# Prompt tiles of an expert layer: rows of two tables fetched one by one or as pairs, and a pair's weight on another engine

## The chip, the cores and the metric

One core of a Trainium2 chip runs the whole kernel. The metric is the device time of one execution in microseconds. The kernel before took 2439.59 us, the median of 3 runs (2439.34 to 2439.66).

## The reference

Two layers of a streaming encoder, on 256 prompt tokens and on 128 sample tokens (8 streams of 16). A layer has a mixing half (pooling, gated MLP, differential attention, and their projections) and a PEER half, which concerns us: a token picks 128 of 16384 experts, and each expert is a row of `u_tab` and a row of `v_tab`, 1024 floats each.

```python
def block(args):
    hx, ei, gt = args
    a = jnp.einsum('tkd,td->tk', u_tab[ei], hx)
    w = gt * jax.nn.gelu(a, approximate=False)
    return jnp.einsum('tk,tkd->td', w, v_tab[ei])
```

The chosen rows are different for every token, so they are gathered from memory: 6 tiles of 128 tokens, 128 experts each, 4 KB for u and 4 KB for v.

## The kernel before, in words

The two tables lie side by side in memory (`uv`), so that one gather can fetch u alone, v alone, or both as a pair of 8 KB. A gather fetches one expert's row for each of the 128 tokens of a tile. Tiles 0 and 3 are the sample's in layers 0 and 1; tiles 1, 2 and 4, 5 are the prompt's.

`ORDER` (from line 107) is the list of gathers in the order in which POOL issues them; an entry is `u`, `v` or `f` (a pair), and its place in the list is its position. The ring holds 18 rows or 9 pairs (`NR`, `SLOT`). Tiles 4 and 5 are fetched as pairs (`FUSED`); tiles 0 to 3 as single rows, all u of a tile before its v, with the u of the next tile mixed between the v of one tile (`HEAD`, `LAG`, `mixed`).

A single u row is multiplied with the token and summed on VectorE (`dot`, L847). When all 128 are there, ScalarE makes one Gelu of the tile (`gelu`, L548), VectorE multiplies by the gates (`weights`, L862), and the weights are turned and spread into `Wd`. Four v rows at a time are then weighed and added in PSUM by PE (`batch`, L1333). For a pair, VectorE makes the dot (L847), ScalarE the Gelu of one column (`gelu_one`, L556), VectorE a 128x128 diagonal of weight times gate (`diagonal`, L857; `NDG` = 3 of them), and PE multiplies the v half of the pair with it (`weigh_one`, L1318). Diagonal and product of a pair stand one position later in the programs than its dot. After a tile, ScalarE copies the sum out of PSUM (`outputs`), PE turns it (`turn_outputs`, L1341), and VectorE adds it to the residual (`y_residual`, L874); `Y_BANK`, `YT_BANK` and `Y_FREE` say in which PSUM banks and what must be free first.

Everything else of a layer is a `front(n)`: norm, 18 z steps (`T_Z`, L1376), attention, 8 output steps (`T_OUT`, L1516, L1053, L1054), a second norm, 16 query steps (`T_PQ`, L1544, scores L1533, top-k L1065) and the choice of experts (`experts`, which writes the gather indices `eU` and the gates). Fronts 0 and 2 are the sample's in layers 0 and 1, fronts 1 and 3 the prompt's; a prompt front chooses experts for two tiles, the second of them during the first one's gathers. Each engine has its own program, and each program calls `tick(n, k)` ahead of step k of front n:

```python
def tick_at(n, k):
    a, b = SPAN[n]
    last = T_EXP + 8
    if k >= last:
        t = T0[n] + 1
        return b + LEAD + (FIRST_OF[t] - LEAD - b - LEAD) * (k + 1 - last) // 8
    cost = FIRST if n == 1 else COST[:last]
    return a + (b - a) * sum(cost[:k + 1]) // sum(cost)
```

A tick first does the engine's share of all positions below the returned one (`gathers`), then goes on with the step. So the spans in `SPAN` and the costs in `COST` and `FIRST` set beside which gathers a front runs. Before, front 1 lies on positions 0 to 209, front 2 on 385 to 728 (u of tile 2, v of tiles 1 and 2), and front 3 on 795 to 1000 (u and v of tile 3). The weights of a front come on SP's queue into a ring of four (`wring`), each chunk once the one four before it has been used.

Of the kernel before, what the change touches and what calls it, by code (L numbers as in the profile page):

```python
# [83 lines left out]
NBATCH = P // 4  # L84
LAG = 16
HEAD = 104


def rows(kind, t, a, b):
    return [(kind, t * P + i) for i in range(a, b)]  # L90


def mixed(x, y):
    return [e for pair in zip(x, y) for e in pair]


FUSED = (4, 5)
TURNED = tuple(t for t in range(TILES) if t not in FUSED)
TI = {t: i for i, t in enumerate(TURNED)}
FI = {t: i for i, t in enumerate(FUSED)}  # L100
NDG = 3

ORDER = []
for _l in range(DEPTH):
    _t = 3 * _l
    if _l:
# [3 lines left out]
    ORDER += rows("u", _t, 0, P) + rows("v", _t, 0, HEAD) + mixed(rows("v", _t, HEAD, P), rows("u", _t + 1, 0, P - HEAD))  # L110
    ORDER += rows("u", _t + 1, P - HEAD, P) + rows("u", _t + 2, 0, LAG) + mixed(rows("u", _t + 2, LAG, P), rows("v", _t + 1, 0, P - LAG))
    ORDER += rows("v", _t + 1, P - LAG, P)
    ORDER += rows("v", _t + 2, 0, HEAD) + mixed(rows("v", _t + 2, HEAD, P), rows("u", _t + 3, 0, P - HEAD))
END = len(ORDER)
# [5 lines left out]
OUT_AT = {AT["f" if t in FUSED else "v", t * P + P - 1] + 1: t for t in range(TILES)}  # L120
RES_AT = {p + (3 if t < TILES - 1 else 0): t for p, t in OUT_AT.items()}
RES_OF = {t: p for p, t in RES_AT.items()}
Y_BANK = (2, 2, 2, 2, 4, 2)
YT_BANK = (2, 2, 2, 2, 6, 6)
Y_FREE = (None, None, None, None, None, 3)

# [54 lines left out]
def build(nc, a, o):  # L181

    ctx = ExitStack()
    with ctx:
# [105 lines left out]
        def sem(name):  # L290
            return ctx.enter_context(nc.semaphore(name))
# [28 lines left out]
        f_gelu, f_diag, f_pe = sem("f_gelu"), sem("f_diag"), sem("f_pe")  # L320
        v_pe, y_ev, y_pe, y_add = sem("v_pe"), sem("y_ev"), sem("y_pe"), sem("y_add")

# [164 lines left out]
        def _(act):  # L487
# [12 lines left out]
            act.preload_act_table_set(LOG_EXP)  # L500
            act.wait_ge(line_pe, 1)
# [44 lines left out]
            def gelu(t):  # L546
                act.wait_ge(u_dot, (t + 1) * P)
                act.activation(adot[t % 3][:], adot[t % 3][:], ACT.Gelu).then_inc(gelu_done, 1)  # L548
                if t < T0[UNITS - 1]:
                    act.preload_act_table_set(LOG_EXP)  # L550
# [42 lines left out]
            def front(n):  # L593
# [16 lines left out]
                for u in range(ZN):  # L610
# [167 lines left out]
        def _(dve):  # L778
# [84 lines left out]

            def y_residual(t):

                dve.wait_ge(y_pe, t + 1)
                m = mods[t // 3]
                row = 5 * KD
                x = xg[int(t % 3 > 0)]
                if t % 3:  # L870
                    cols = slice((t % 3 - 1) * P, (t % 3) * P)
                    for k in range(KD):
                        src = ps[:, YT_BANK[t] + k // 4, k % 4 * P:(k % 4 + 1) * P]
                        ins = stt(x[:, k, cols], src, m[:, row + k, 0:1], x[:, k, cols], ALU.mult, ALU.add)  # L874
                    step(ins, y_add)
                    return
                y = ysb[0].rearrange("p (k b s) -> p k b s", k=KD, b=NB)
                src = ps[:, 2:4, :].rearrange("p v (k b s) -> p (v k) b s", k=4, b=NB)
                step(tt(y, src, m[:, row:row + KD, 1:C9].unsqueeze(3).broadcast_to([P, KD, NB, NS]), ALU.mult), chain)
                step(tt(x[:].rearrange("p k n -> p (k n)"), x[:].rearrange("p k n -> p (k n)"), ysb[0], ALU.add), y_add)  # L880

# [314 lines left out]
        def _(pe):  # L1196
# [54 lines left out]
            def gathers(to):  # L1251
                for p in range(at_[0], to):
                    if TOK_AT.get(p, 0) in FUSED:
                        tokens(TOK_AT[p])
                    if p and ORDER[p - 1][0] == "f":
                        weigh_one(p - 1)
                    if p in OUT_AT:
                        turn_outputs(OUT_AT[p])
                    if p in WT_AT:
                        turn_weights(WT_AT[p])  # L1260
                    if TOK_AT.get(p, 0) and TOK_AT[p] not in FUSED:
# [46 lines left out]
            def weigh_one(p):  # L1308
# [27 lines left out]

            def turn_outputs(t):

                pe.wait_ge(y_ev, t + 1)
                for k in range(KD):  # L1340
                    ins = nc.tensor.transpose(ps[:, YT_BANK[t] + k // 4, k % 4 * P:(k % 4 + 1) * P], ysb[int(t % 3 > 0)][:, k * P:(k + 1) * P], idn)  # L1341
                ins.then_inc(y_pe, 1)
# [332 lines left out]
```

## Time and profile before

| | us |
|---|---|
| median of 3 runs | 2439.59 |
| the profiled execution | 2438.66 |
| its span, first to last instruction | 2436.8 |
| PE busy (matmuls) | 1570.5 (64%) |
| VectorE busy | 1450.4 (60%) |
| POOL busy | 1253.8 (51%) |
| ScalarE busy | 264.1 (11%) |

969.17 MB are moved, 398 GB/s over the span; mean granted TensorE clock 0.831. PE's busy time is that of pipelined matmuls; the granted clock has two levels, 0.5 (1.2 GHz) and 1.0 (2.4 GHz), and a mean over a stretch lies between. The profiled execution is 0.9 us under the median.

### The profile page before, as it was taken

How to read it: one execution, taken by the hardware profiler on the slowest of the kernel's cores; microseconds unless marked ns; L12 is line 12 of the kernel's file. 1: busy time of each engine (PE TensorE's matmuls, PEld its weight loads, DVE VectorE, ACT ScalarE, POOL GpSimd, SP SyncE). 2: the span in 40 equal slices, each digit the busy share in tenths (PEclk: the TensorE clock that was granted, in tenths of full speed). 3: DMA queues.
4: the chain of work that ended last, by engine and by line, in shares of the span. 5: the costliest groups of instructions: out<-in, count | busy, mean ns of one | idle time of the engine just before them, and what ended most of it. 6: DMA issues, size and time to landing. Idle time of an engine off the chain costs nothing.

```text
span 2436.8 us, 22449 instructions
## 1 busy us (share of the span) xinstructions
PE 1570.5 (64%) x7578; PEld 845.9 (35%) x7578; DVE 1450.4 (60%) x3496; ACT 264.1 (11%) x815; POOL 1253.8 (51%) x1345
## 2 busy tenths in 40 slices
PE   4888676695300166455665377399677777777776
PEld 2656564452000143123331056266222223322222
DVE  1225999736499945545351488915556668655655
ACT  1111211210000010100100021211000001000000
POOL 2111556666777666566567675645743333333331
PEclk8979887897655587577778688699789998999999
DMA  9998999999999999999999999999999999999997
GB/s 377 374 379 292 354 409 397 409 409 409 409 409 409 369 395 408 409 409 410 409 409 409 409 409 409 400 348 409 376 419 420 420 420 398 420 419 420 420 420 308
DMA packets 223145, 969.17 MB, mean 398 GB/s; under 512 B 25684, under 2 KB 26708, under 8 KB 183864
## 3 DMA queue, kind: packets, MB, share of 16 engines
q0 software_dynamic: 191104, 850.51, 87.0%
q1 hardware_dynamic: 31920, 117.22, 12.5%
q8 instruction: 62, 1.02, 0.2%
q14 instruction: 51, 0.42, 0.0%
q10 hardware_dynamic: 8, 0.01, 0.0%
HBM read 962.38 MB, written 5.27 MB: 397 GB/s over the span
## 4 chain that ended last, share of the span: by engine, by line
PE 33%; DMA 30%; DVE 22%; POOL 7%; issue 6%; ACT 1%; SPq 1%; DVEq 0%; POOLq 0%; ACTq 0%
DMA ring<-in_uv,eV 13%; PE ps L1318 13%; DVE ring L847 12%; DMA pair<-in_uv,eU 8%; PE ps L1333 6%; PE ps L1544 6%; POOL ring L484 5%; DMA ring<-in_uv,eU 5%; DMA wring<-in_win 2%; DVE dg L857 2%; PE ps L1516 2%; POOL ring L479 1%; PE ps L1376 1%; DMA wring<-in_wpq 1%; PE ps L1217 1%
## 5 line engine op out<-in xcount | busy, mean ns | idle before, releaser
L847 DVE CUSTOM_DVE_ANT_0 ring<-ring,ps 128x1024 f32<-128x1024 f32 x512 | 600.9, 1218 | 289.5 <-DMA ring<-in_uv,eU 196.5
L484 POOL DMA_INDIRECT ring<-in_uv,eV x512 | 490.3, 958 | 320.5 <-PE ps L1333 179.3
L479 POOL DMA_INDIRECT ring<-in_uv,eU x512 | 488.1, 953 | 251.0 <-DVE adot L847 115.2
L1318 PE MATMUL ps<-pair,dg 128*128 128x512 f32 x1024 | 497.7, 614 | 142.5 <-DVE dg L857 142.2
L1333 PE MATMUL ps<-ring,Wd 128*32 128x512 f32 x2048 | 341.5, 802 | 333.0 <-DMA ring<-in_uv,eV 328.6
L847 DVE CUSTOM_DVE_ANT_0 pair<-pair,ps 128x1024 f32<-128x1024 f32 x256 | 312.3, 1220 | 258.7 <-DMA pair<-in_uv,eU 223.9
L475 POOL DMA_INDIRECT pair<-in_uv,eU x256 | 242.7, 948 | 396.5 <-PE ps L1318 384.2
L1318 PEld LDWEIGHTS ps<-pair,dg 128*128 128x128 f32 x1024 | 178.2, 191 | 460.1 <-issue 459.6
L1333 PEld LDWEIGHTS ps<-ring,Wd 128*32 128x32 f32 x2048 | 72.2, 132 | 531.8 <-issue 527.8
L1544 PE MATMUL ps<-h,wring 128*128 128x128 f32 (+1 forms) x1024 | 196.3, 349 | 22.6 <-ACT h L589 16.0
L1544 PEld LDWEIGHTS ps<-h,wring 128*128 128x128 f32 x1024 | 165.6, 204 | 81.9 <-issue 59.8
L1376 PE MATMUL ps<-h,wring 128*128 128x128 f32 (+1 forms) x768 | 143.4, 348 | 30.0 <-DMA wring<-in_win 11.3
L1376 PEld LDWEIGHTS ps<-h,wring 128*128 128x128 f32 x768 | 126.7, 206 | 53.6 <-issue 34.1
L1065 DVE MAX8 sv<-sc 128x8 f32<-128x128 f32 x160 | 40.6, 287 | 174.0 <-ACT sc L491 172.2
L556 ACT ACTIVATE adot<-adot 128x1 f32<-128x1 f32 x256 | 51.8, 203 | 630.6 <-DVE adot L847 630.6
L457 POOL DMA_DIRECT2D wada<-in_wada x42 | 22.5, 536 | 184.0 <-PE ps L1217 184.0
L1516 PE MATMUL ps<-h,wring 128*128 128x128 f32 (+1 forms) x512 | 97.1, 347 | 16.5 <-ACT rs L495 10.8
L1516 PEld LDWEIGHTS ps<-h,wring 128*128 128x128 f32 x512 | 81.5, 200 | 46.0 <-issue 14.3
L857 DVE TENSOR_SCALAR dg<-cst,adot,gate 128x128 f32<-128x128 f32 x256 | 88.3, 345 | 4.2 <-ACT adot L556 2.2
L1296 PE MATMUL ps<-cst,eF 128*128 128x128 f32 x4 | 1.8, 438 | 126.4 <-DVE eU L1180 126.4
L1380 PEld LDWEIGHTS ps<-wring,h 128*128 128x128 f32 x576 | 68.0, 197 | 9.3 <-issue 8.2
L1380 PE MATMUL ps<-wring,h 128*128 128x128 f32 x576 | 69.2, 281 | 0.7 <-ACT vtok L491 0.7
(214 smaller groups left out, 1177.2 us busy)
## 6 DMA issues: line engine op xcount, KB each, us to landing
wada<-in_wada POOLq DMA_DIRECT2D x42, 1024.0 KB, 10.1
wring<-in_win SPq DMA_DIRECT2D x72, 512.0 KB, 7.0
wring<-in_wpq SPq DMA_DIRECT2D x64, 576.0 KB, 7.6
wring<-in_wout SPq DMA_DIRECT2D x32, 512.0 KB, 6.9
ring<-in_uv,eU POOLq DMA_INDIRECT x512, 13.2
ring<-in_uv,eV POOLq DMA_INDIRECT x512, 13.3
wada<-in_wada SPq DMA_DIRECT2D x6, 1024.0 KB, 13.8
wring<-in_ckT SPq DMA_DIRECT2D x8, 512.0 KB, 6.8
```

The costliest lines, as they stand in the source:

```text
L475: g.indirect_dma_start(pair[SLOT[p] // 2][:], None, a["uv"], bass.IndirectOffsetOnAxis(ap=eU[t % 3][:, i:i + 1], axis=0)).then_inc(ld_r[SL ...
L479: g.indirect_dma_start(ring[SLOT[p]][:], None, one_row, bass.IndirectOffsetOnAxis(ap=eU[t % 3][:, i:i + 1], axis=0)).then_inc(ld_r[SLOT[p] ...
L484: g.indirect_dma_start(ring[SLOT[p]][:], None, one_row, bass.IndirectOffsetOnAxis(ap=eV[t % 3][:, tok:tok + 1], axis=0)).then_inc(ld_r[SLO ...
L556: act.activation(one, one, ACT.Gelu).then_inc(f_gelu, 1)
L847: nc.vector.tensor_tensor_reduce(row, row, ps[:, 0:2, :].rearrange("p b d -> p (b d)"), 1.0, 0.0, ALU.mult, ALU.add, adot[t % 3][:, k:k + ...
L857: ts(dg[f % NDG][:], cst[:, C_ID:C_ID + P], adot[t % 3][:, i:i + 1], gate[t % 3][:, i:i + 1], ALU.mult, ALU.mult).then_inc(f_diag, 1)
L1318: ins = mm(ps[:, Y_BANK[t] + half, :], dg[f % NDG][:], pair[SLOT[p] // 2][:, D + half * 512:D + (half + 1) * 512], start=(i == 0), stop=(i ...
L1333: ins = mm(ps[QUAD * q:QUAD * q + QUAD, 2 + half, :], Wd[:, QUAD * q + c, :], ring[SLOT[at4[q]]][:, half * 512:(half + 1) * 512], start=(c ...
L1376: ins = mm(ps[:, 4 + u % 2, 0:N], weight("z", u, k), h[:, k, :], start=(k == 0), stop=(k == KD - 1))
L1380: ins = mm(ps[:, 4 + u % 2, i * P:(i + 1) * P], h[:, k, i * P:(i + 1) * P], weight("z", u, k), start=(k == 0), stop=(k == KD - 1))
L1516: ins = mm(ps[:, 4 + c % 2, 0:N], weight("out", c, k), h[:, k, :], start=(k == 0), stop=(k == KD - 1))
L1544: ins = mm(ps[:, 4 + u % 2, 0:N], weight("pq", u, k), h[:, k, :], start=(k == 0), stop=(k == KD - 1))
```

## The change

Tiles 1 and 2 are fetched as pairs too, and nothing is mixed any more: the tiles come one after another, tile 0 and tile 3 with all u and then all v. There are now 1024 positions: 0 to 255 tile 0, 256 to 383 tile 1, 384 to 511 tile 2, 512 to 767 tile 3, then tiles 4 and 5. Front 1 lies on positions 0 to 232, front 2 on 368 to 496, front 3 on 516 to 744.

A pair's weight is made on ScalarE alone: Gelu of the column, then a copy of it scaled by the gate, then a copy of the identity scaled by it (`weigh_diagonal`). VectorE's `diagonal` goes. ScalarE's diagonal and PE's product stand at the pair's own position, no longer one later. Because Gelu and Ln or Exp need different function tables, `log_exp` loads the Ln and Exp table ahead of each use if a Gelu came since. Tiles 0 and 1 turn and add their output in two halves through bank 7 (`HALVED`, `y_half`), and the next tile's first product waits for the copy out of PSUM instead of the residual.

```diff
-FUSED = (4, 5)
+FUSED = (1, 2, 4, 5)
...
-for _l in range(DEPTH):
-    _t = 3 * _l
-    if _l:
-        ORDER += rows("u", _t, P - HEAD, P) + rows("v", _t, 0, P) + rows("f", _t + 1, 0, P) + rows("f", _t + 2, 0, P)
-        continue
...
+for _t in range(TILES):
+    ORDER += rows("f", _t, 0, P) if _t in FUSED else rows("u", _t, 0, P) + rows("v", _t, 0, P)
...
+HALVED = (0, 1)
...
-YT_BANK = (2, 2, 2, 2, 6, 6)
-Y_FREE = (None, None, None, None, None, 3)
+YT_BANK = (7, 7, 2, 2, 6, 6)
+Y_FREE = (None, None, None, 2, None, 3)
...
-SPAN = ((0, 0), (0, FIRST_OF[T0[1]] - LEAD), (AT["u", 2 * P] + 1, AT["v", 2 * P] + HEAD - 16), (RES_OF[2] + 1, FIRST_OF[T0[3]] - LEAD))
+SPAN = ((0, 0), (0, FIRST_OF[T0[1]] - LEAD), (FIRST_OF[2] - 16, FIRST_OF[3] - 16), (RES_OF[2] + 1, FIRST_OF[T0[3]] - LEAD))
...
             def rsqrt(dst, src, size, taken):
 
+                log_exp()
                 step(act.activation(dst, src, ACT.Ln, bias=cst[:, C_EPS:C_EPS + 1], scale=1.0 / size), taken)
                 return act.activation(dst, dst, ACT.Exp, scale=-0.5)
 
+            held = [None]
+
+            def log_exp():
+                if held[0] != LOG_EXP:
+                    act.preload_act_table_set(LOG_EXP)
+                held[0] = LOG_EXP
...
                     if p < END and ORDER[p][0] == "f":
-                        gelu_one(ORDER[p][1])
+                        weigh_diagonal(ORDER[p][1])
...
-            def gelu_one(m):
-
+            def weigh_diagonal(m):
+
+                t, i = m // P, m % P
+                f = FI[t] * P + i
                 act.wait_ge(u_dot, m + 1)
-                one = adot[m // P % 3][:, m % P:m % P + 1]
-                act.activation(one, one, ACT.Gelu).then_inc(f_gelu, 1)
+                one = adot[t % 3][:, i:i + 1]
+                step(act.activation(one, one, ACT.Gelu), f_gelu)
+                held[0] = None
+                if i == 0:
+                    act.wait_ge(sel_done, t + 1)
+                step(copy(one, one, scale=gate[t % 3][:, i:i + 1]), f_gelu)
+                if f >= NDG:
+                    act.wait_ge(f_pe, f - NDG + 1)
+                copy(dg[f % NDG][:], cst[:, C_ID:C_ID + P], scale=one).then_inc(f_diag, 1)
...
-                    if p and ORDER[p - 1][0] == "f":
-                        diagonal(ORDER[p - 1][1])
                     if p in RES_AT:
-                        y_residual(RES_AT[p])
+                        y_residual(*RES_AT[p])
...
-            def diagonal(m):
-
-                t, i = m // P, m % P
-                f = FI[t] * P + i
-                dve.wait_ge(f_gelu, f + 1)
-                if f >= NDG:
-                    dve.wait_ge(f_pe, f - NDG + 1)
-                ts(dg[f % NDG][:], cst[:, C_ID:C_ID + P], adot[t % 3][:, i:i + 1], gate[t % 3][:, i:i + 1], ALU.mult, ALU.mult).then_inc(f_diag, 1)
...
-                    if TOK_AT.get(p, 0) in FUSED:
+                    ahead = p > 0 and "f" in (ORDER[p - 1][0], ORDER[min(p, END - 1)][0])
+                    if TOK_AT.get(p, 0) and ahead:
                         tokens(TOK_AT[p])
-                    if p and ORDER[p - 1][0] == "f":
-                        weigh_one(p - 1)
-                    if p in OUT_AT:
-                        turn_outputs(OUT_AT[p])
+                    if p in BACK_AT:
+                        turn_outputs(*BACK_AT[p])
                     if p in WT_AT:
                         turn_weights(WT_AT[p])
...
+                    if p < END and ORDER[p][0] == "f":
+                        weigh_one(p)
                     if p < END and ORDER[p][0] == "v" and ORDER[p][1] % 4 == 3:
                         batch(ORDER[p][1] // 4)
...
-                if i == 0 and Y_FREE[t] is not None:
+                if i == 0 and t - 1 in HALVED:
+                    pe.wait_ge(y_ev, t)
+                elif i == 0 and Y_FREE[t] is not None:
                     pe.wait_ge(y_add, Y_FREE[t] + 1)
```

## Rows read from the trace of the kernel before

**Rows 1.** The page's slices: GB/s moved in 40 equal slices of the span.
```profile
GB/s 377 374 379 292 354 409 397 409 409 409 409 409 409 369 395 408 409 409 410 409 409 409 409 409 409 400 348 409 376 419 420 420 420 398 420 419 420 420 420 308
```
**Rows 2.** Windows: busy time of each engine in five stretches.
```profile
core 0: us, PE busy (x) PEld busy (x) DVE busy (x) ACT busy (x) POOL busy (x), PEclk, DMA share, GB/s
750.00:900.00 150.00, 42.38 (x272) 31.44 (x276) 120.86 (x210) 11.32 (x26) 100.18 (x103) 0.64 0.99 387
900.00:1265.00 365.00, 211.40 (x1411) 111.99 (x1403) 172.25 (x418) 28.38 (x88) 227.41 (x242) 0.73 1.03 409
1500.00:1650.00 150.00, 93.14 (x454) 64.81 (x455) 90.50 (x197) 27.14 (x73) 80.15 (x84) 0.74 0.99 381
1800.00:2000.00 200.00, 154.86 (x320) 54.08 (x319) 129.15 (x307) 16.23 (x80) 74.55 (x80) 1.00 1.01 420
2000.00:2050.00 50.00, 32.68 (x69) 13.34 (x68) 41.44 (x77) 6.33 (x20) 18.33 (x18) 0.85 0.99 400
```
**Rows 3.** Timeline (start us, us, engine): one pair of tile 4, and the last two products.
```profile
1902.33 1.22 DVE L847 CUSTOM_DVE_ANT_0 pair<-pair,ps 128x1024 f32<-128x1024 f32 x1 [1.00 <-DMA pair<-in_uv,eU]
...
1903.59 0.20 ACT L556 ACTIVATE adot<-adot 128x1 f32<-128x1 f32 x1 [2.29 <-DVE adot L847]
...
1903.96 1.95 PE L1318 MATMUL ps<-pair,dg 128*128 128x512 f32 x4 [0.54 <-DVE dg L857]
...
1904.82 1.22 DVE L847 CUSTOM_DVE_ANT_0 pair<-pair,ps 128x1024 f32<-128x1024 f32 x1 [1.00 <-DMA pair<-in_uv,eU]
...
2424.47 3.67 PE L1318 MATMUL ps<-pair,dg 128*128 128x512 f32 x8 [0.53 <-DVE dg L857]
```
**Rows 4.** Groups by line and shape, 800 to 1290 us: busy us, mean ns.
```profile
L919 DVE TENSOR_TENSOR h<-h,rs 128x512 f32<-128x512 f32 x4 | 2.8, 688 | 0.6 <-ACT rs L496 0.6
...
L491 ACT ACTIVATE qkT<-ps 128x128 f32<-128x128 f32 x8 | 2.2, 277 | 38.0 <-PE ps L1376 38.0
```
**Rows 5.** Timeline: a query step of front 2, its copy and its top-k.
```profile
1159.22 1.95 PE L1544 MATMUL ps<-h,wring 128*128 128x128 f32 x16
...
1159.73 0.29 DVE L1065 MAX8 sv<-sc 128x8 f32<-128x128 f32 x1 [4.54 <-ACT sc L491]
...
1161.25 0.28 DVE L1068 FIND_INDEX8 si<-sv,sc 128x8 uint32<-128x128 f32 x1
...
1161.43 0.28 ACT L491 ACTIVATE sc<-ps 128x128 f32<-128x128 f32 x1
```
**Rows 6.** DMA issues: line, queue, count, KB each, us from issue to landing.
```profile
wring<-in_win SPq DMA_DIRECT2D x72, 512.0 KB, 7.0
wring<-in_wpq SPq DMA_DIRECT2D x64, 576.0 KB, 7.6
```
**Rows 7.** Timeline: two output steps of front 2 (32 matmul records).
```profile
1069.48 3.84 PE L1516 MATMUL ps<-h,wring 128*128 128x128 f32 x32
...
1071.57 0.29 DVE L1053 TENSOR_TENSOR resid<-ps,mods 128x128 f32<-128x128 f32 x1 [2.24 <-PE ps L1516]
1071.90 0.29 DVE L1054 TENSOR_TENSOR x<-x,resid 128x128 f32<-128x128 f32 x1
```
**Rows 8.** Timeline of ScalarE: a table load, and the operation after it.
```profile
2040.40 1.28 ACT L762 ACT_TABLE_LOAD   x1
2041.70 0.31 ACT L762 ACTIVATE tv<-tv 128x128 f32<-128x128 f32 x1
```
**Rows 9.** Line L556: table loads of Gelu, ns min/median/max, first and last start.
```profile
L556 ACT ACT_TABLE_LOAD  x2: 1283/1283/1283, 1733.7 to 2042.0; - x2
```
**Rows 10.** Windows of 2 us: a gap on PE and what follows (columns as rows 2).
```profile
1138.00:1140.00 2.00, 0.31 (x4) 0.19 (x8) 1.67 (x5) 0.00 (x0) 1.39 (x3) 1.00 1.02 406
...
1142.00:1144.00 2.00, 2.00 (x12) 1.87 (x9) 0.51 (x2) 0.00 (x0) 1.62 (x2) 0.50 1.01 404
```
**Rows 11.** Timeline of PE alone: eleven product matmuls after a gap.
```profile
2017.57 6.92 PE L1318 MATMUL ps<-pair,dg 128*128 128x512 f32 x11 [8.42 <-DVE dg L857]
```
**Rows 12.** Groups of PE by line and shape, 900 to 1265 us: the batches.
```profile
L1333 PE MATMUL ps<-ring,Wd 128*32 128x512 f32 x592 | 113.3, 906 | 148.5 <-DMA ring<-in_uv,eV 144.0 <-issue 4.4
```

More of the change, by code:

```diff
@@ L84 @@
 NBATCH = P // 4
-LAG = 16
-HEAD = 104
 def rows(kind, t, a, b):
     return [(kind, t * P + i) for i in range(a, b)]
-def mixed(x, y):
-    return [e for pair in zip(x, y) for e in pair]
-FUSED = (4, 5)
+FUSED = (1, 2, 4, 5)
 TURNED = tuple(t for t in range(TILES) if t not in FUSED)
@@ L120 @@
 OUT_AT = {AT["f" if t in FUSED else "v", t * P + P - 1] + 1: t for t in range(TILES)}
-RES_AT = {p + (3 if t < TILES - 1 else 0): t for p, t in OUT_AT.items()}
-RES_OF = {t: p for p, t in RES_AT.items()}
+HALVED = (0, 1)
+BACK_AT = {p + 2 * half: (t, half) for p, t in OUT_AT.items() for half in range(1 + (t in HALVED))}
+RES_AT = {p + 2 * half + (0 if t == TILES - 1 else 1 if t in HALVED else 3): (t, half) for p, t in OUT_AT.items() for half in range(1 + (t in HALVED))}
+RES_OF = {t: p for p, (t, half) in sorted(RES_AT.items())}
+BACK = {(t, half): sum(1 + (s in HALVED) for s in range(t)) + half + 1 for t in range(TILES) for half in range(1 + (t in HALVED))}
 Y_BANK = (2, 2, 2, 2, 4, 2)
-YT_BANK = (2, 2, 2, 2, 6, 6)
-Y_FREE = (None, None, None, None, None, 3)
+YT_BANK = (7, 7, 2, 2, 6, 6)
+Y_FREE = (None, None, None, 2, None, 3)
 SIZE = [2 if kind == "f" else 1 for kind, n in ORDER]
@@ L548, in gelu @@
                 act.activation(adot[t % 3][:], adot[t % 3][:], ACT.Gelu).then_inc(gelu_done, 1)
+                held[0] = None
                 if t < T0[UNITS - 1]:
-                    act.preload_act_table_set(LOG_EXP)
-            def gelu_one(m):
+                    log_exp()
+            def weigh_diagonal(m):
+                t, i = m // P, m % P
+                f = FI[t] * P + i
                 act.wait_ge(u_dot, m + 1)
-                one = adot[m // P % 3][:, m % P:m % P + 1]
-                act.activation(one, one, ACT.Gelu).then_inc(f_gelu, 1)
+                one = adot[t % 3][:, i:i + 1]
+                step(act.activation(one, one, ACT.Gelu), f_gelu)
+                held[0] = None
+                if i == 0:
[4 more added lines that the diff above has]
+                copy(dg[f % NDG][:], cst[:, C_ID:C_ID + P], scale=one).then_inc(f_diag, 1)
             def diagonals(t):
@@ L653, in front @@
                         act.wait_ge(lamdot, l + 1)
+                        log_exp()
                         act.activation(lam[:, 0:2], lam[:, 0:2], ACT.Exp).then_inc(lamexp, 1)
@@ L678, in front @@
                         act.wait_ge(a_done, t)
+                    log_exp()
                     for u in range(2 * H):
@@ L862, in weights, with y_residual @@
                 tt(adot[t % 3][:], adot[t % 3][:], gate[t % 3][:], ALU.mult).then_inc(w_done, 1)
-            def y_residual(t):
-                dve.wait_ge(y_pe, t + 1)
+            def y_residual(t, half):
+                dve.wait_ge(y_pe, BACK[t, half])
                 m = mods[t // 3]
@@ L869, in y_residual @@
                 x = xg[int(t % 3 > 0)]
+                ks = range(4 * half, 4 * half + 4 if t in HALVED else KD)
+                last = half or t not in HALVED
                 if t % 3:
                     cols = slice((t % 3 - 1) * P, (t % 3) * P)
-                    for k in range(KD):
-                        src = ps[:, YT_BANK[t] + k // 4, k % 4 * P:(k % 4 + 1) * P]
+                    for k in ks:
+                        bank = YT_BANK[t] + k // 4 * (t not in HALVED)
+                        src = ps[:, bank, k % 4 * P:(k % 4 + 1) * P]
                         ins = stt(x[:, k, cols], src, m[:, row + k, 0:1], x[:, k, cols], ALU.mult, ALU.add)
-                    step(ins, y_add)
+                    step(ins, y_add if last else y_half)
                     return
[L877 to L880, printed above, removed]
+                n, bank = len(ks), YT_BANK[t]
+                flat = slice(ks[0] * P, ks[0] * P + n * P)
+                y = ysb[0][:, flat].rearrange("p (k b s) -> p k b s", k=n, b=NB)
+                src = ps[:, bank:bank + n // 4, :].rearrange("p v (k b s) -> p (v k) b s", k=4, b=NB)
+                step(tt(y, src, m[:, row + ks[0]:row + ks[0] + n, 1:C9].unsqueeze(3).broadcast_to([P, n, NB, NS]), ALU.mult), chain)
+                xs = x[:].rearrange("p k n -> p (k n)")[:, flat]
+                step(tt(xs, xs, ysb[0][:, flat], ALU.add), y_add if last else y_half)
             def spread(m, g, row, k0, k1):
@@ L1252, in gathers @@
                 for p in range(at_[0], to):
-                    if TOK_AT.get(p, 0) in FUSED:
+                    ahead = p > 0 and "f" in (ORDER[p - 1][0], ORDER[min(p, END - 1)][0])
+                    if TOK_AT.get(p, 0) and ahead:
                         tokens(TOK_AT[p])
-                    if p and ORDER[p - 1][0] == "f":
-                        weigh_one(p - 1)
-                    if p in OUT_AT:
-                        turn_outputs(OUT_AT[p])
+                    if p in BACK_AT:
+                        turn_outputs(*BACK_AT[p])
                     if p in WT_AT:
                         turn_weights(WT_AT[p])
-                    if TOK_AT.get(p, 0) and TOK_AT[p] not in FUSED:
+                    if TOK_AT.get(p, 0) and not ahead:
                         tokens(TOK_AT[p])
+                    if p < END and ORDER[p][0] == "f":
+                        weigh_one(p)
                     if p < END and ORDER[p][0] == "v" and ORDER[p][1] % 4 == 3:
@@ L1335, in batch, with turn_outputs @@
                 ins.then_inc(v_pe, 1)
-            def turn_outputs(t):
+            def turn_outputs(t, half):
                 pe.wait_ge(y_ev, t + 1)
-                for k in range(KD):
-                    ins = nc.tensor.transpose(ps[:, YT_BANK[t] + k // 4, k % 4 * P:(k % 4 + 1) * P], ysb[int(t % 3 > 0)][:, k * P:(k + 1) * P], idn)
+                if half:
+                    pe.wait_ge(y_half, t + 1)
+                for k in range(4 * half, 4 * half + 4 if t in HALVED else KD):
+                    bank = YT_BANK[t] + k // 4 * (t not in HALVED)
+                    ins = nc.tensor.transpose(ps[:, bank, k % 4 * P:(k % 4 + 1) * P], ysb[int(t % 3 > 0)][:, k * P:(k + 1) * P], idn)
                 ins.then_inc(y_pe, 1)
```

9 lines of the change are left out of this document (3 added, 6 removed).

## The prediction

> **What bounds the kernel now.** I read the page's slices first. The moved bytes per slice stand at 408 to 410 GB/s in the middle third and near 420 in the last one, with a few dips [rows 1]: the transfers set the pace nearly everywhere. The windows give the stretches. From 900 to 1265 us, with single rows of u and v and the front of the sample's second layer beside them, 409 GB/s were moved while PE worked 211 of 365 us; from 1800 to 2000 us, in a tile fetched as pairs, 420 GB/s at full clock. The two dips that matter are 750 to 900 us (387 GB/s) and 1500 to 1650 us (381) [rows 2]. In the first, VectorE is busy 121 of 150 us, with the expert choice of tile 2 between dots. The kernel is thus already close to what its transfers take, and a change can win little; it can lose wherever an engine's program falls behind the transfers.
>
> The timeline of one pair shows the second thing. A dot starts every 2.49 us; Gelu starts 1.26 us after its dot; the product starts 1.63 us after it, and occupies PE for 1.95 us alone, or 1.72 us more for each pair behind another (two take 3.67) [rows 3]. In that loop nothing but transfers is waited for.
>
> **The change, part by part.** The sum is made against the profiled execution, 2438.7 us (span 2436.8 and 1.9 around it); the median of the runs is 0.9 above it, and I leave that out.
>
> *Transfers of tiles 1 and 2.* 128 rows of 4 KB at 409 GB/s are 1.28 us, so u and v apart cost 2.56 us and a pair 2.49 [rows 2, 3]; 256 pairs give 0.07 x 256 = 17 us. POOL issues 256 gathers fewer, off the path. The expert choice of tile 2 now stands among pairs, each needing one dot in 2.49 us instead of one in 1.28 to 2.56: the dip at 750 us goes, (409 - 387)/409 x 150 = 8 us. Front 3 spreads over 228 positions instead of 205, so its dip, worth 10 us, is partly filled: 5, between 0 and 10. Gains: 30 us.
>
> *The pair's work.* VectorE loses 256 diagonals; ScalarE gets, per pair, Gelu 0.20, a one-column copy of the same shape (0.20) and a 128x128 copy. The trace has none from SBUF with a scale; the same shape from PSUM takes 0.28, between one column's 0.20 and twice 0.28, so 0.68 in all, 0.6 to 1.0 [rows 3, 4]. In tiles without a front this lies under the 2.49 us and costs nothing; without that cover it would cost 0.68 per pair. The same holds for the product, moved from one position later to its own.
>
> *Front 2, which now runs inside tile 2.* Here I see the cost. Before, it ran beside single rows, whose batches on PE need nothing from VectorE or ScalarE once the weights stand. Now SPAN puts it on positions 368 to 496, and each step has pairs ahead of it on all three engines: behind PE's wait for a diagonal stand the front's matmuls, behind ScalarE's wait for a dot stand the front's evictions, behind VectorE's front work stand the next dots. SP's weight loads wait for the matmuls that use them, POOL's gathers for the products. So a step runs as one chain.
>
> A query step (16 of them, exactly 2 pairs each): dot and hand-over 1.26; ScalarE 0.68; hand-over 0.12, a little less than the 0.17 between Gelu's end and a product's start; two products 3.44; from the start of the query matmuls to the start of top-k, through scores and copy, 2.49; top-k 1.80 [rows 3, 5]. That closes a ring, since the next dots stand behind top-k in VectorE's order: 9.8 us. The transfers need 2 x 2.49 and 576 KB at 420 GB/s, 1.40: 6.4 us [rows 2, 3, 6]. Excess 3.4 x 16 = 54 us.
>
> An output step (8, at 1.75 pairs): matmuls to VectorE 2.09; two VectorE operations 0.62; 1.26 + 0.68 + 0.12; products 1.75 x 1.72 = 3.0: 7.8 us against 1.75 x 2.49 + 1.25 = 5.6 [rows 3, 6, 7]. Excess 2.2 x 8 = 18 us.
>
> A z step (18, at 1.67 pairs): VectorE is ahead; matmuls, of the shape and number of an output step's, with hand-over 2.1, eviction 0.28, 0.68 + 0.12, products 2.9: 6.0 against 5.4 [rows 3, 4, 6, 7]. Excess 11 us.
>
> *Table switches.* Every Ln or Exp of the front now stands between Gelus. The row of a load is 1.28 us, and the next operation starts 1.30 us after the load's start [rows 8]. Five places in the first norm and the z steps, two switches each: 13 us on the chain. An evicting copy among Gelus needs no load: Gelu's line loads only twice although tile 4's output was copied in between [rows 9]. The Trainium skill (ScalarE: Activation LUTs, What ACT_TABLE_LOAD costs) puts a drain of about 1.38 us on top of the 1.28 us load, 2.66 a switch; the trace leaves no room for it here (1.30 from start to start), and my sum goes by the trace.
>
> *The clock.* In a query step PE is idle for 9.8 - 3.4 - 2.2 = 4.2 us. At 1138 us an idle of some 1.7 us was followed by a granted clock of 0.50, the 1.2 GHz level [rows 10]; after 8.4 us of idle, eleven matmuls took 6.92 us [rows 11], where at 2.4 GHz they take 11 x 0.43 + 0.23 = 5.0. So a resumption costs about 2.0 us: 16 x 2 = 32 in the query steps, 8 x 2 = 16 in the output steps (idle 2.8 us). Nothing, if the clock holds: that is the lower end.
>
> *The rest of front 2.* Attention stands on 27 pairs; no row shows it beside pairs. Between 0 and twice the z steps' excess per pair (24/30 = 0.8): I take 0.8 x 27 = 22, the nearest steps' price. Second norm: four VectorE passes of 0.69 (2.8), a switch pair of 2.6, eight sums as long as an output step's matmuls (2.1) and three products behind them (5.2): 13 with nothing beside [rows 3, 4, 7, 8]. Expert choice: 18 pairs; in tile 4 such a list cost (420 - 400)/420 x 50 = 2.4 us [rows 2]; with a full queue behind it I take 8, 2 to 10. Tile change and first norm: about 20 us of chain against the cover of nine pair buffers, 9 x 2.49 = 22: nothing, or 15 if the buffers are already held. The halved residual (two groups of four at 0.34) and its extra wait stand inside that; tile 2's products start after the copy instead of the whole residual, worth 3 us at most.
>
> Sum: 24 (z with switches) + 54 + 32 + 18 + 16 + 22 + 13 + 8 = 187 us lost, 30 won: 2438.7 - 30 + 187 = **2596 us**. With full clock and no attention excess: 187 - 48 - 22 = 117, giving 2526; with 44 for attention and 15 for the tile change: 224, giving 2633.
>
> **Rivals.** (a) *The front hides.* In tile 2 PE needs 128 x 1.72 = 220 us of products and, for the front from 900 to 1265 us, 211 - 113 of batches = 98 [rows 2, 12], with some 36 of z steps ahead of that; the transfers need 128 x 2.49 and about 62 for the weights, 381. By busy time, 354, it fits, and then only the gains stand: 2409 us, faster. Against it: the ring above, in which the engines take turns; it decides where the chain of a query step falls under 6.4 us. Chance 0.07.
> (b) *The chain is there, but the clock holds and attention and norm hide:* 2490 to 2530 us. For it: the gaps are interrupted by matmuls. 0.17.
> (c) *Dearer table switches.* If each held ScalarE for twice its load, 18 switches in front 2 (nine places) would cost another 1.28 us each: 23 us, 2619 us. The 1.30 us speak against it [rows 8]. The Trainium skill's price (ScalarE: Activation LUTs) is about that. 0.06.
> (d) *PE stays at 1.2 GHz through tile 2:* products 3.4 us a pair, 128 x 1.72 = 220 us more than my products, less the 48 already counted: up to 2750. For it, only that busy shares fall; against it, the 900 to 1265 us stretch with a mean of 0.73 [rows 2]. 0.06.
> (e) *The pair does not fit ScalarE,* because the copies would each bring a table switch: 2.6 us more per pair in four tiles, over 2900. The two loads speak against it. 0.01.
> My forecast: 0.63.
>
> **How the numbers follow.** The forecast is the likeliest case, 2596. Its own ends are 2526 and 2633; (b) reaches down to 2490, (c) lies inside. I draw the range from 2505 to 2660, which leaves out (a), (d), (e) and a part of (b): two in ten. A measurement of this kernel tells 0.2% from no change, about 5 us. Faster: (a), 0.07. Within 0.2%: 0.02, where gains and a small excess meet. Slower: 0.91.
>
> **What would show it.** In the profile after, tile 1 should run at 420 GB/s and clock 1.0; the dip at 750 us should be gone; then a stretch of some 570 us for tile 2 with transfers well under 400 GB/s, PE near 60% busy, clock between 0.6 and 0.9, and a query step every 11 to 12 us. The page's groups should show PE's products waiting for ScalarE's diagonal, and ScalarE's table loads should rise by about 18. Tiles 4 and 5 should look as before. I am wrong if tile 2 takes less than 420 us, if the step lasts 7 us, or if the loss lies in another tile.

## The result, and the profile after

The changed kernel took 2595.16 us (median of 4 runs, 2593.74 to 2600.35) against 2439.47 (2439.23 to 2439.66), a ratio of 1.0636, 95% interval 1.0623 to 1.0649. Its profiled span is 2593.5 us, 156.7 more than before.

The page of the kernel after, its slices and four of its groups, is read first:

```profile
PEclk8889867997999988988877899769989999999999
GB/s 378 377 375 306 365 409 402 409 408 411 420 420 420 407 371 256 293 312 343 253 210 221 242 404 409 409 407 404 409 398 420 420 420 419 418 420 420 420 420 322
...
L1326 PE MATMUL ps<-pair,dg 128*128 128x512 f32 x2048 | 1045.5, 649 | 376.9 <-ACT dg L480 376.6
...
L464 POOL DMA_INDIRECT pair<-in_uv,eU x512 | 488.2, 954 | 1055.7 <-PE ps L1326 1011.0
...
L480 ACT ACTIVATE dg<-cst,adot 128x128 f32<-128x128 f32 x512 | 205.4, 401 | 58.3 <-PE ps L1326 42.8
...
L480 ACT ACTIVATE adot<-adot,gate 128x1 f32<-128x1 f32 x512 | 150.7, 294 | 16.6
```

Against the slices of before [rows 1], nearly the whole loss is one hole of nine slices, the fifteenth to the twenty-third, at 210 to 371 GB/s. To its right the slices stay at 398 or more up to the last one: the dips at 348 and 376 GB/s beside front 3 have become 404 to 409. The groups tell who waits for whom: products wait 377 us for ScalarE's diagonal, and the gathers wait for the products.

The windows of after, by stage (columns as [rows 2]): tile 1 without a front; then from the first z matmul to attention, attention, output and second norm, query steps, expert choice to the end of tile 2's products; then tile 4; last, the first steps at the change from tile 1 to tile 2, and the whole of tile 2's pairs.

```profile
670.00:850.00 180.00, 139.76 (x288) 48.48 (x286) 97.83 (x211) 64.28 (x215) 67.62 (x72) 1.00 1.01 420
...
951.00:1095.00 144.00, 104.85 (x441) 66.06 (x439) 44.91 (x85) 45.55 (x128) 28.19 (x30) 0.89 0.75 273
1095.00:1188.60 93.60, 71.72 (x360) 35.39 (x359) 38.87 (x70) 35.81 (x113) 25.54 (x27) 0.82 0.85 341
1188.60:1279.80 91.20, 59.58 (x214) 35.03 (x212) 30.93 (x60) 20.99 (x63) 15.97 (x17) 0.85 0.73 266
1279.80:1461.70 181.90, 116.72 (x389) 66.14 (x388) 56.56 (x168) 34.07 (x119) 28.17 (x30) 0.78 0.61 222
1461.70:1553.70 92.00, 71.98 (x168) 31.57 (x167) 71.75 (x180) 35.58 (x116) 39.61 (x40) 0.91 0.92 368
...
1960.00:2150.00 190.00, 147.51 (x304) 51.49 (x304) 103.57 (x219) 67.77 (x227) 70.95 (x76) 1.00 1.01 420
...
1003.80:1022.40 18.60, 14.80 (x56) 9.48 (x56) 6.18 (x14) 4.10 (x13) 2.81 (x3) 0.72 0.48 162
...
1013.30:1551.00 537.70, 377.72 (x1367) 204.21 (x1367) 231.67 (x545) 151.66 (x484) 123.39 (x129) 0.84 0.75 283
```

No engine is full in any stage: ScalarE, which got the new work, is busy 34 of 182 us in the query steps, and PE 117. Where pairs stand without a front (tiles 1 and 4 above) 420 GB/s are moved, so I count as lost in a stage its length times (1 - GB/s / 420). That gives 50.4, 17.6, 33.4, 85.8 and 11.4 us, together 198.6. The span grew by 156.7, so 42 were won elsewhere.

The timeline of one query step of after shows the chain:

```profile
1376.00 0.29 DVE L1070 MAX8 sv<-sc 128x8 f32<-128x128 f32 x1 [8.46 <-ACT sc L480]
...
1377.85 1.22 DVE L855 CUSTOM_DVE_ANT_0 pair<-pair,ps 128x1024 f32<-128x1024 f32 x1
...
1379.11 0.20 ACT L556 ACTIVATE adot<-adot 128x1 f32<-128x1 f32 x1 [3.14 <-DVE adot L855]
1379.34 0.29 ACT L480 ACTIVATE adot<-adot,gate 128x1 f32<-128x1 f32 x1
1379.67 0.40 ACT L480 ACTIVATE dg<-cst,adot 128x128 f32<-128x128 f32 x1
...
1380.22 6.59 PE L1326 MATMUL ps<-pair,dg 128*128 128x512 f32 x8 [4.56 <-ACT dg L480]
...
1386.65 1.95 PE L1555 MATMUL ps<-h,wring 128*128 128x128 f32 x16
...
1389.17 0.30 DVE L1070 MAX8 sv<-sc 128x8 f32<-128x128 f32 x1 [8.95 <-ACT sc L480]
```

Top-k to top-k is 13.17 us: 1.85 to the dot, 1.26 to Gelu, 0.96 on ScalarE, 0.15 to the products, 6.43 to the query matmuls, 2.52 to the next top-k. Each engine's idle time ends with the one before it in the ring. The eight product matmuls take 6.59 us after 4.56 us of idle, against 3.67 at full clock [rows 3].

This step is one of the longer ones. The query matmuls of the stage's first, second and last step:

```profile
1279.80 1.95 PE L1555 MATMUL ps<-h,wring 128*128 128x128 f32 x16
...
1286.57 1.95 PE L1555 MATMUL ps<-h,wring 128*128 128x128 f32 x16
...
1461.74 1.95 PE L1555 MATMUL ps<-h,wring 128*128 128x128 f32 x16
```

The first step takes 6.77 us, since no top-k stands ahead of its dots yet; the 14 behind it take 175.2 us, 12.5 each.

### The profile page after: what moved, and what is told of

The parts are those of the page before. It is cut to its first block, busy times and chain, and to the rows that moved or that the text cites. A ratio compares the mean times of both kernels' runs of the same rounds, so it can differ in the third digit from the quotient of the medians.

```text
span 2593.5 us, 23617 instructions
## 1 busy us (share of the span) xinstructions
PE 1906.2 (73%) x7574; PEld 1016.5 (39%) x7574; DVE 1384.4 (53%) x3238; ACT 685.6 (26%) x2107; POOL 1011.1 (39%) x1089
## 4 chain that ended last, share of the span: by engine, by line
PE 35%; DMA 34%; DVE 19%; ACT 6%; issue 4%; POOL 3%; SPq 1%; POOLq 0%; DVEq 0%; ACTq 0%
DMA pair<-in_uv,eU 24%; PE ps L1326 17%; DVE ring L855 8%; PE ps L1555 6%; DVE pair L855 4%; DMA ring<-in_uv,eV 3%; PE ps L1341 3%; POOL ring L473 2%; DMA ring<-in_uv,eU 2%; PE ps L1387 2%; DMA wring<-in_win 2%; ACT dg L480 2%; PE ps L1527 2%; DMA wring<-in_wpq 1%; ACT adot L480 1%
## 5 line engine op out<-in xcount | busy, mean ns | idle before, releaser
L1326 PE MATMUL ps<-pair,dg 128*128 128x512 f32 x2048 | 1045.5, 649 | 376.9 <-ACT dg L480 376.6
L855 DVE CUSTOM_DVE_ANT_0 pair<-pair,ps 128x1024 f32<-128x1024 f32 x512 | 617.8, 1220 | 537.9 <-DMA pair<-in_uv,eU 455.8
L464 POOL DMA_INDIRECT pair<-in_uv,eU x512 | 488.2, 954 | 1055.7 <-PE ps L1326 1011.0
L1326 PEld LDWEIGHTS ps<-pair,dg 128*128 128x128 f32 x2048 | 389.7, 205 | 993.7 <-issue 993.7
L468 POOL DMA_INDIRECT ring<-in_uv,eU x256 | 244.3, 954 | 163.8 <-DVE adot L855 95.9
L855 DVE CUSTOM_DVE_ANT_0 ring<-ring,ps 128x1024 f32<-128x1024 f32 x256 | 297.1, 1217 | 11.5 <-DMA ring<-in_uv,eU 5.9
L473 POOL DMA_INDIRECT ring<-in_uv,eV x256 | 245.7, 960 | 145.8 <-PE ps L1341 78.0
L556 ACT ACTIVATE adot<-adot 128x1 f32<-128x1 f32 x512 | 102.8, 201 | 747.3 <-DVE adot L855 747.2
L480 ACT ACTIVATE dg<-cst,adot 128x128 f32<-128x128 f32 x512 | 205.4, 401 | 58.3 <-PE ps L1326 42.8
L1341 PE MATMUL ps<-ring,Wd 128*32 128x512 f32 x1024 | 143.8, 688 | 68.8 <-DMA ring<-in_uv,eV 68.7
L1387 PE MATMUL ps<-h,wring 128*128 128x128 f32 (+1 forms) x768 | 143.5, 347 | 20.3 <-ACT h L596 10.3
L480 ACT ACTIVATE adot<-adot,gate 128x1 f32<-128x1 f32 x512 | 150.7, 294 | 16.6
L446 POOL DMA_DIRECT2D wada<-in_wada x42 | 22.5, 538 | 184.7 <-PE ps L1222 184.7
```

What stands on the lines that cost most here:

```text
L464: g.indirect_dma_start(pair[SLOT[p] // 2][:], None, a["uv"], bass.IndirectOffsetOnAxis(ap=eU[t % 3][:, i:i + 1], axis=0)).then_inc(ld_r[SL ...
L468: g.indirect_dma_start(ring[SLOT[p]][:], None, one_row, bass.IndirectOffsetOnAxis(ap=eU[t % 3][:, i:i + 1], axis=0)).then_inc(ld_r[SLOT[p] ...
L473: g.indirect_dma_start(ring[SLOT[p]][:], None, one_row, bass.IndirectOffsetOnAxis(ap=eV[t % 3][:, tok:tok + 1], axis=0)).then_inc(ld_r[SLO ...
L480: return act.activation(dst, src, ACT.Copy, **k)
L556: step(act.activation(one, one, ACT.Gelu), f_gelu)
L855: nc.vector.tensor_tensor_reduce(row, row, ps[:, 0:2, :].rearrange("p b d -> p (b d)"), 1.0, 0.0, ALU.mult, ALU.add, adot[t % 3][:, k:k + ...
```

## The experiments

My theory: front 2 stands between pairs in the in-order programs of PE, ScalarE and VectorE, so that its steps and the pairs close rings in which the engines take turns. Rivals: the lower clock is most of it; the table switches are most of it; the pair's work on ScalarE is the fault, not the front's place. The lost time by stage, worked out as above, for all kernels (us):

| kernel | z steps | attention | output, norm | query | end | sum |
|---|---|---|---|---|---|---|
| after | 50.4 | 17.6 | 33.4 | 85.8 | 11.4 | 198.6 |
| dots ahead | 49.8 | 25.9 | 25.6 | 10.2 | 20.2 | 131.8 |
| dots and diagonals ahead | 39.9 | 18.4 | 0.1 | 0.6 | 15.1 | 74.1 |
| gaps filled | 50.0 | 18.3 | 33.2 | 56.1 | 11.4 | 168.9 |
| product one later | 9.4 | 13.2 | 0.1 | 49.7 | 9.2 | 81.7 |
| no switches | 30.6 | 13.0 | 32.9 | 86.9 | 11.1 | 174.6 |
| all three | 8.9 | 20.6 | 0.2 | 2.6 | 17.1 | 49.4 |
| diagonal on VectorE | 12.6 | 11.1 | 22.5 | 72.7 | 13.9 | 132.8 |
| tuned leads | 14.6 | 10.3 | 0.1 | 2.2 | 3.1 | 30.4 |

Between the kernels the sums differ as the profiled times do, within 3 us, but for the diagonal on VectorE, where 10 us lie outside front 2. A single stage is good to some 5 us only: the z steps of product one later and of tuned leads both last 109.5 us, at 384 and 364 GB/s.

**Dots ahead.** In front 2, VectorE does the dots of six more positions before each front operation, from position 392 on; of the 18 z steps only the last six have the lead.

```diff
+def lead_at(n, k, lead):
+    to = tick_at(n, k)
+    if n == 2 and to >= FIRST_OF[2] + 8:
+        return min(to + lead, FIRST_OF[3])
+    return to
...
-                gathers(tick_at(n, k))
+                gathers(lead_at(n, k, 6))
```

> The changed kernel with one edit: in front 2, VectorE's program does its dots 6 positions ahead of the tick (from position 392 on, up to the end of tile 2); ScalarE and PE keep their order. Theory (a ring through program order: top-k, dots, diagonals, products, query matmuls, scores, top-k): top-k (1.8 us) and the dot (1.26) leave the ring; a query step falls from the 12.5 us of the changed kernel's trace to about 7.0 (0.95 + 0.1 + 3.44 + 2.49), an output step from about 10 to about 7.5; the time falls by about 110 us, to 2485. Rival 1 (PE's work at the granted clock sets the step): query steps stay above 11 us, under 40 us won. Rival 2 (table switches are the cost): 2590 or more.

Measured: 2527.17 us, ratio 1.0356 (1.0335 to 1.0376). The timeline of PE and a window of the query steps of this kernel:

```profile
1325.85 3.67 PE L1331 MATMUL ps<-pair,dg 128*128 128x512 f32 x8 [1.31 <-ACT dg L485]
...
1332.84 3.67 PE L1331 MATMUL ps<-pair,dg 128*128 128x512 f32 x8 [1.31 <-ACT dg L485]
```
```profile
1300.00:1380.00 80.00, 65.59 (x306) 41.93 (x305) 46.65 (x135) 22.82 (x88) 22.48 (x24) 1.00 0.99 382
```

The step is 6.99 us and the clock 1.00: the ring of the query steps runs through VectorE's order, and opening it brings the clock back too. What is left of the step is ScalarE's pair work, for which PE still waits 1.31 us. The time fell by 68 us, not by the 110 expected: the query stage won 76, but attention and the end lost 17 more. That dots which go first make the front's own VectorE work late is the likely reason: further down, all three, with leads in attention, loses 20.6 us there, and tuned leads, without them, 10.3.

**Dots and diagonals ahead.** The same, and ScalarE's diagonals lead by two positions (`lead_at(n, k, 2)` in its program).

> As the kernel with the dots 6 positions ahead, and in front 2 ScalarE's diagonals 2 positions ahead as well (three diagonal buffers allow no more). Theory: PE then finds its first two diagonals ready at each tick, so a query step is PE's own work, 3.44 + 1.9 + 0.4 = 5.7 us, below the 6.4 of the transfers; tile 2 runs at nearly 420 GB/s but for attention and norms: 2400 to 2450 us, so about 150 to 190 won and perhaps faster than the kernel before (2439.5). Rival (three diagonal buffers or the clock hold PE): query steps of 8 us or more and 2480 or more.

Measured: 2472.8 us, 1.0133 (1.0116 to 1.015). Query and output steps now lose next to nothing (417 and 419 GB/s), so both rings pass through ScalarE as well. The z steps still lose 39.9, which I had not expected, and so the 2400 to 2450 us were missed: 12 of the 18 z steps stand ahead of position 392, where the leads begin.

**Gaps filled.** 14 transposes of the identity into a free PSUM bank behind each step's scores keep PE busy; the order of the work is unchanged.

```diff
+                    if n == 2 and u:
+                        pe.wait_ge(y_add, 2)
+                        for _i in range(14):
+                            nc.tensor.transpose(ps[:, 7, 0:P], idn, idn)
```

> The changed kernel with 14 transposes of a constant into an unused PSUM bank behind the scores of each query step of front 2 (no result is read), 3.2 to 3.5 us of PE work at full clock in the 4.6 us in which PE waits. Theory: the granted clock stays at 1.0 in the query steps, products take 3.4 to 3.7 us instead of 5.1 to 6.6, a step 10.2 us instead of 12.5: 15 steps, 30 to 35 us won, about 2562. Rival (the clock costs nothing, because other waits end last): 2590 to 2600. If the transposes outlast the wait, slower than 2600.

Measured: 2569.35 us, 1.0528 (1.0507 to 1.0549). A window and a step of this kernel:

```profile
1300.00:1430.00 130.00, 91.54 (x516) 65.11 (x514) 51.58 (x155) 28.23 (x99) 24.03 (x26) 1.00 0.72 261
```
```profile
1344.31 1.69 PE L1562 MATMUL ps<-cst 128*128 128x128 f32 x14
1349.04 3.67 PE L1326 MATMUL ps<-pair,dg 128*128 128x512 f32 x8 [3.04 <-ACT dg L480]
...
1359.28 3.67 PE L1326 MATMUL ps<-pair,dg 128*128 128x512 f32 x8 [3.03 <-ACT dg L480]
```

The transposes take 1.69 us, half of what I had expected, and still the granted clock is 1.00 in this window instead of 0.78, the products take 3.67 us again, and the step is 10.24. The query stage lost 56.1 instead of 85.8: the clock is 30 us of it, the ring 56. The whole run won 26.

**Product one later.** PE does a pair's product at the next position, as in the kernel before; all else stays.

```diff
+                    if p and ORDER[p - 1][0] == "f":
+                        weigh_one(p - 1)
...
-                    if p < END and ORDER[p][0] == "f":
-                        weigh_one(p)
```

> The changed kernel with one part undone: PE's product of a pair stands one position later again, the rest as changed. Theory: of the two products of a query step the first belongs to a pair whose diagonal is ready, so PE does it while VectorE is at top-k and the dot; the ring loses 1.7 us and PE's gap shrinks below 3 us: about 2.5 us less in each of 16 query steps, 1 to 2 us less in 8 output and 18 z steps: 2530 to 2550. Rival (where the product stands does not matter, only that pairs stand ahead of each step): 2590 to 2600.

Measured: 2479.44 us, 1.016 (1.014 to 1.018): 116 us faster than after, far more than I expected. Two windows (z steps, output and norm) and two query steps of this kernel:

```profile
941.10:1050.60 109.50, 95.47 (x442) 62.02 (x442) 54.72 (x102) 46.34 (x131) 27.67 (x29) 0.94 0.98 384
...
1138.60:1199.00 60.40, 48.26 (x213) 29.11 (x212) 30.93 (x60) 21.00 (x63) 15.92 (x17) 0.97 1.02 419
```
```profile
1247.06 1.88 PE L1326 MATMUL ps<-pair,dg 128*128 128x512 f32 x4
1251.79 3.65 PE L1326 MATMUL ps<-pair,dg 128*128 128x512 f32 x4 [2.84 <-ACT dg L480]
```

The z steps lose 9.4 instead of 50.4, output and norm 0.1 instead of 33.4, the query steps 49.7 instead of 85.8. With the product at its own position, PE waits for a diagonal that stands in ScalarE's program behind the eviction of what PE has only just computed. One position later, PE has the next front matmuls to do while ScalarE works, and one of a query step's two products stands ahead of the wait. The query steps still last 10.22 us, and the clock does not hold in them: the product behind the 2.84 us of idle takes 3.65 us, the one ahead of it 1.88.

**No switches.** Single pairs use Exp in place of Gelu, which is left out, so ScalarE needs one table in front 2.

> The changed kernel with Exp in place of the Gelu of a single pair (so the Gelu of tiles 1, 2, 4 and 5 is left out, and outputs differ), which needs no other table than the fronts' Ln and Exp: the 18 loads of front 2 go, and four of the expert choices. Theory (a load costs its 1.28 us and stands on the chain, with the clock falling in some of the gaps it makes): 20 to 35 us won, 2560 to 2575, nearly all in z steps and attention, none in the query steps (12.5 us as before). Rival 1 (a switch costs twice as much or more): 45 us or more won. Rival 2 (the loads lie beside other waits): under 8 us.

Measured: 2571.96 us, 1.0542 (1.0523 to 1.0561), 23 us faster than after. The window of the z steps of this kernel:

```profile
950.30:1075.00 124.70, 96.92 (x442) 62.87 (x440) 44.95 (x85) 34.40 (x120) 28.35 (x30) 0.95 0.87 317
```

20 of the 24 us come from the z stage, with eight of the eighteen loads. There ScalarE is busy 11.2 us less (8 x 1.28 = 10.3 are the loads) and PE 7.9 us less at a clock of 0.95 instead of 0.89: here a switch costs its load and some of PE's clock. The query steps, which have none, did not change.

**All three.** Product one later, dots and diagonals ahead, the leads in every tile of pairs.

> Product one position later, VectorE's dots up to 6 and ScalarE's diagonals up to 2 positions ahead of the tick, in every tile fetched as pairs but for its first 8 positions. Theory (each edit opens the ring at another step: the later product the z and output steps, the earlier dots and diagonals the query steps): the time lost against 420 GB/s in front 2 falls from 199 us to 25 to 40 (z 8, attention 13, experts 9), 2420 to 2435, faster than the kernel before by 0.2 to 0.8%. Rival (the edits win the same microseconds): 2460 or more.

Measured: 2448.68 us, 1.0037 (1.0023 to 1.0051), short of the forecast. A wait and a window of this kernel, in the expert choice at the end of tile 2:

```profile
1373.40 0.48 PE L1309 MATMUL ps<-cst,eF 128*128 128x128 f32 x1 [25.58 <-DVE eU L1192]
```
```profile
1370.00:1380.00 10.00, 6.60 (x10) 2.87 (x11) 6.36 (x12) 2.99 (x8) 0.94 (x1) 0.57 0.09 15
```

PE waited 25.58 us for the list of experts, with products behind it in its order; the pair buffers stayed full and the transfers fell to 15 GB/s. VectorE was busy for 24 of these 25.6 us: with six dots that stood ahead of that list, 7 us, and else with the expert choice itself.

**Diagonal on VectorE.** The new order and the new places of the fronts, with the pair's work as before: Gelu on ScalarE, the diagonal on VectorE one position later, the product one later.

> The new order of gathers and fronts with the pair work of the kernel before: Gelu on ScalarE, diagonal on VectorE one position after its dot, product one position later. Beside the run with only the product later (2479.4) it tells what ScalarE's share is worth. Theory: in a query step product a now waits for two dots and two diagonals on VectorE (3.2 us) instead of one dot and ScalarE's 0.95 (2.3): 11.1 us instead of 10.2, 16 steps, and 18 diagonals in the expert choice: 2490 to 2505. Rival (ScalarE's three operations, 0.95 us, are the longer way): 2460 to 2470.

Measured: 2539.28 us, 1.0408 (1.0389 to 1.0427). A query step of this kernel on PE:

```profile
1286.17 5.37 PE L1331 MATMUL ps<-pair,dg 128*128 128x512 f32 x8 [3.82 <-DVE dg L861]
```

It is 60 us slower than the same kernel with the diagonal on ScalarE (product one later), 51 of them in front 2; the sign was as expected, the size above it. The ring then passes VectorE twice. So the move to ScalarE is good by itself, with the diagonal's place that comes with it (at its own position, not one later; the two were not tried apart), and the rival that blames it falls. The order with the fronts' places and the halved output costs 100 us against the kernel before (2539.3 - 2439.5).

**Tuned leads.** As all three, but in front 2 the leads hold from the output to the query steps only, and PE and ScalarE first do the products and diagonals up to ten positions ahead of the next tile before they wait for the list of experts.

```diff
+    if n == 2 and not T_OUT <= k < T_EXP:
+        return to
...
+                            gathers(FIRST_OF[t] - 10)
```

> Product one position later; dots 6 and diagonals 2 positions ahead only in the output and query steps of front 2 and in the expert choices beside tiles 1 and 4; and at the end of front 2 PE and ScalarE do the pairs up to position 501 before they turn the indices. Theory: the run with all three edits everywhere lost 49 us in front 2, of which 17 at its end, where PE waited 25.6 us for the indices with products behind it, and 7 in attention, where the earlier dots stood ahead of the attention's own VectorE work; here z 9, attention 13, outputs 0, query 3, experts 5 to 9 are lost, about 32: 2428 to 2438, faster than the kernel before by 0.1 to 0.5%. Rival (the end of the front is bound by VectorE's expert choice, whoever waits): 2445 to 2452.

Measured: 2432.4 us (2424.71 to 2434.05, 5 runs) against 2441.96 (2437.0 to 2442.93, 9 runs) of the kernel before on the same chip, 0.9963 (0.995 to 0.9977): the one version that beats the kernel before, by 0.4%. The windows of its z steps, its query steps and its end, in a run of 2424.71 us, the fastest of the five:

```profile
942.70:1052.20 109.50, 94.12 (x442) 60.30 (x442) 54.51 (x102) 46.33 (x131) 27.45 (x29) 0.95 0.94 364
...
1198.40:1283.90 85.50, 83.83 (x388) 54.46 (x389) 51.75 (x145) 28.78 (x109) 27.15 (x29) 0.98 1.00 409
1283.90:1383.60 99.70, 76.86 (x178) 33.56 (x176) 78.51 (x206) 36.49 (x120) 40.73 (x42) 0.90 1.00 407
```

In the query steps PE is busy 83.8 of 85.5 us. They now stand at their bound by busy time and move 409 GB/s, with the same pairs and the same front as in after.

## Why the prediction was right

The forecast was 2596.0 us and the range 2505 to 2660. The cause was right: front 2 closes rings with the pairs, and most is lost in the query steps. That the total came within 1 us was luck: the z steps were priced 26 us and the expert choice 3 too low, output and norm 14 and attention 4 too high, and the gains 12 too low.

- **Query steps:** 86 us forecast (54 ring, 32 clock), 85.8 measured, but not as summed: 16 steps of 11.8 us were forecast, and 14 of 12.5 in the ring were measured, with one of 6.77 ahead of them; the sixteenth ends in the next stage. At full clock the ring is 10.24 us, as the filled gaps show, and not 9.8 (ScalarE's part is 0.28 of the difference), and the clock costs 2.3 a step and not 2.0. Filling the gaps splits the stage into 56 and 30. PE's busy time says the same of the clock: 116.72 us against 84.99 for 390 matmuls with the dots ahead, 31.7 more.
- **z steps with switches:** 24 forecast, 50.4 measured: the step that failed. The ring of a step was right (6.76 us with two pairs where the switches don't reach, as in the fence below; the forecast's terms give 6.6). Three things were missed. The change of tiles lies inside this stage, and I had priced it at nothing under nine pair buffers: 18.6 us at 162 GB/s lost 11.4, since products stood behind the front's work on all three engines, and the gathers behind the products. The switches cost 20 with the clock's share, where the forecast had 13. These two are 18 of the 26 us; the other 8 I can't place. And the price of the product's own position was never asked for: I wrote that it costs nothing in tiles without a front, and let it stand inside the steps' sums; one position later, the z steps lose 9.4 us in all.
- **Output and second norm:** 18 + 16 + 13 = 47 forecast, 33.4 measured. The granted clock there was 0.85, not the query steps' 0.78; PE's busy time was 59.6 us against 48.3 with dots and diagonals ahead, so the clock cost 11 and not 16. The eight output steps lost 24 us of the 33, the norm 10. (They run beside 13 pairs and not 14 as I had counted, which leaves the excess of a step at 2.2.) Attention: 22 and 17.6. Expert choice: 8 and 11.4.
- **Gains:** 30 forecast, 42 measured as the remainder. The rate of tile 1 is as forecast (420 GB/s at clock 1.00), and the dip at 750 us is gone. Of front 3's dip, worth 10 us, the forecast took 5, and it nearly vanished. With 17 for the rate and 8 for the dip that makes some 35. Windows of 20 us of both traces, compared at equal bytes moved, put the rest ahead of tile 1 (about 2), in tile 3 (2) and in tiles 4 and 5 (3).
- **ScalarE's pair:** 0.68 us forecast, 0.96 measured from Gelu's start to the end of the diagonal. The copies with a column as their scale take 0.294 (one column) and 0.401 us (128), where I had taken unscaled ones, 0.20 and 0.28, from the trace of before. The Trainium skill (ScalarE: Activation LUTs, What ACT_TABLE_LOAD costs) has some 93 ns for each such operand; the trace agrees: 0.294 - 0.201 = 0.093.

A z step and a pair of switches of after:

```profile
955.04 3.67 PE L1326 MATMUL ps<-pair,dg 128*128 128x512 f32 x8 [1.31 <-ACT dg L480]
...
961.80 3.67 PE L1326 MATMUL ps<-pair,dg 128*128 128x512 f32 x8 [1.31 <-ACT dg L480]
...
1000.26 0.69 ACT L485 ACTIVATE rs<-ps,cst 128x512 f32<-128x512 f32 x1
1001.63 1.28 ACT L556 ACT_TABLE_LOAD   x1
1002.92 0.20 ACT L556 ACTIVATE adot<-adot 128x1 f32<-128x1 f32 x1
...
1004.03 5.25 PE L1326 MATMUL ps<-pair,dg 128*128 128x512 f32 x8 [5.39 <-ACT dg L480]
```

**The rivals.** (a) fell: busy time did not bound front 2, the rings did; the tuned leads show that it could have. (b) fell: the clock did not hold. (c), dearer switches, fell: the loads rose from 13 to 31, as forecast, and 18 of the 31 stand in front 2. Gelu follows its load by 1.29 us, and taking all 18 away won 24, or 1.3 each, against the 46 of twice the load. The Trainium skill (ScalarE: Activation LUTs, What ACT_TABLE_LOAD costs) has 2.66 us a switch; that is not what the timeline shows. The 20 us over the eight loads of the z steps come near it, but two fifths of that are PE's clock. (d) fell: the clock was 0.78 to 0.91 in tile 2's stages, not 0.5. (Its own terms give 2768 us, not 2750.) (e) fell: the copies brought no loads.

Of the signs named ahead, tile 1, the clock and the groups came as written, and tiles 4 and 5 but for the 3 us that they won. The step was longer, 12.5 us, and PE was busy 70% of tile 2's stretch, not 60. Tile 2's pairs took 538 us and the forecast's stretch was 570; but the hole begins with the last ten or so pairs of tile 1, since front 2 starts 16 positions ahead of tile 2.

**The parts of the change,** by runs that add up: the order, the fronts' places and the halved output +100 us, the diagonal on ScalarE -60, the product at its own position +116. They hold in that order only, as each works on the same rings: with the product later, the query steps still lost 50 us that the dots ahead also win.

**Left open.** Not explained are the 9 us of z and 10 to 13 of attention that stay with the product one later, and 8 of the z steps' 50 us. Other places for front 2, and more than the three diagonal buffers, were not tried.

## What to carry to other kernels

When a serial stage is laid between steady work in the in-order programs of several engines, ask of each wait whether what it waits for stands behind one's own last product in the other engine's program; if so the engines take turns, and busy shares hide it (ScalarE 34 and PE 117 of 182 us here). One position of delay between producer and consumer was worth 116 us, the largest of the three parts. Sum the ring from the timeline, clock resumption included, and price the same ring at each place where the front meets the pairs, the tile change too.

## What the runs showed that I had not expected

- With idle gaps of 4.56 us before each pair of products the granted clock of the query steps averaged 0.78. With 3.04 us gaps that followed filler matmuls it was 1.00, and with 1.31 us gaps 1.00 as well. In the z steps the same 1.31 us gaps left the products at full speed, too. But the length of a gap alone does not tell: with the product one later, 2.84 us of idle in each step were followed by four matmuls in 3.65 us, twice the 1.88 of the four ahead of them.
- A switch cost more than its load only in the z steps, where PE waits in the same ring: 2.5 us each (20 over 8). In attention, second norm and expert choice it was no more than its load (5.4 over 8).
